# Prompt attention of a sparse-attention layer: head pairs in row halves of TensorE, values stationary, normalised weights

## The chip, the core and the metric

One core of one Trainium2 chip runs the whole program as one launch. The metric is the device time of one execution, in microseconds. The engines work in parallel and meet at semaphores: PE (matrix products into eight PSUM banks of 128 x 512 f32), DVE (vector), ACT (activations), POOL (GpSimd, SBUF only) and SP (here an issuer of DMAs).

## What is computed

One inference step of two layers, a convolution mixer and then sparse attention, for a prompt of 512 tokens and a sample group of 8 sequences with 8 tokens. The change lies in the attention of the prompt group. Cut to that:

```
q, kv, gates, z = nsa_project(x, w_in)           # 16 heads of 64 in 4 groups; gates = sigmoid; z of 1024 columns
kc, vc, ksb, vsb = branch_keys(...)              # compressed keys and values, blocks for selection
o_cmp = masked_softmax(q @ kc) @ vc
o_sel = masked_softmax(q @ k of the selected blocks) @ v
o_win = masked_softmax(q @ kw) @ vw              # causal, window of 512
o = gates0 * o_cmp + gates1 * o_sel + gates2 * o_win
y = (o * silu(z)) @ w_out
```

The prompt has 512 tokens, that is 8 blocks of 64 of which 16 may be selected, and the window is 512: for the prompt, both the selected and the window branch are plain causal attention over 512 tokens, with their own keys and values. Queries have two index parts: head pair `m` holds heads of two groups `g2` in rows 0 to 63 and 64 to 127 of the tile `qT[:, m]`.

## The kernel before, in words

All stages run one after another on the same engines, each engine with its own instruction list, and semaphores set the order. Around the change:

- **Projection.** `x` lies transposed in `xT`. PE makes the kv columns token-major (L432 for four tiles of 128 tokens, L442 for the 64 sample tokens, in column halves of the array that are added afterwards), then q channel-major (L1688: 128 products of 288 tokens, evicted half by ACT at L954, half by DVE at L1249), then z token-major as kv is (L432, L442; ACT takes the sigmoid at L967, DVE multiplies at L1257, and for the sample tile adds the halves first, L1260 to L1264), then the gates (L422). Weights stream through a ring of eight slots filled by SP (`ring_in`, `ring_used`).
- **Turned keys.** Transposes of keys (L1712, L1716) and of the sample rows of z (L1719); SP waits for the sixth of these before it loads 16 early pages.
- **Compressed branch.** Its result is gated and lies in `att` (four query tiles, token-major).
- **Attention of the two other branches.** 128 units: one head, one query tile `i` (of 128 tokens), one branch `br`; 32 units make a loop pass, there are four passes. POOL copies the queries of one head into `qs` with zeros in the other half of the rows (L787), so a product always has 128 rows (L1782, width (i+1)*128). DVE adds the causal mask and takes the negated maximum (L1359), ACT takes the exponential and its sum (L1004), PE transposes the result in blocks of 128 (L1796), ACT copies them out of PSUM (L1012), and PE multiplies with `probT` stationary and 64 value columns moving (L1806). DVE makes 1/sum times the gate (L1346, L1353) and adds the scaled result to `att` (L1368).
- **End of the stage.** DVE multiplies `att` by `zr` (L1375), PE turns it (L412), ACT and DVE copy it out (L401), and the semaphore `oT_ps` lets SP, POOL and DVE begin the sample group: its first scores are L1877, its queries are staged by POOL at L797, its key transposes are L1869, and its value products (L1848) work in column halves.

Of the kernel before, what the change touches and what calls it, by code (L numbers as in the profile page):

```python
# [78 lines left out]
UNITS = [(g2, i, br, c) for c in range(2) for g2 in range(2) for i in range(TP // P) for br in range(2)]  # L79
# [21 lines left out]
def build_program(nc, x_prompt, x_sample, state_conv, cache_kv, cache_win, page_table,  # L101
# [4 lines left out]
    with ctx:  # L106
# [81 lines left out]
        zr = at(154, TT * DM).rearrange("p (t n) -> p t n", t=TT)  # L188
        gates = at(174, TT * 48).rearrange("p (t h j) -> p t h j", t=TT, j=3)
        ktp = at(175, 4 * TP).rearrange("p (s g n) -> p s g n", s=2, g=2)  # L190
        sig = at(186, 2 * 512).rearrange("p (c n) -> p c n", c=2)
# [15 lines left out]
        qs = [at(k, 2 * TP).rearrange("p (g n) -> p g n", g=2) for k in (186, 70)]  # L207
        prob = at(74, 3 * 512).rearrange("p (c n) -> p c n", c=3)
        probT = at(80, 2 * 512).rearrange("p (c n) -> p c n", c=2)
# [103 lines left out]
        zz_ps = sem("zz_ps")  # L313
        zz_sum = sem("zz_sum")
        zz_sg = sem("zz_sg")
        zz_ev = sem("zz_ev")
# [27 lines left out]
        u_pt = sem("u_pt")  # L344
        u_pv = sem("u_pv")
        u_fo = sem("u_fo")
        qs_ready = sem("qs_ready")
        oz_ready = sem("oz_ready")
        oT_ps = sem("oT_ps")
# [17 lines left out]
        oT_ev = [sem(f"oT_ev{w}") for w in range(2)]  # L367
# [145 lines left out]
        def _(sp):  # L513
# [106 lines left out]
            sp.wait_ge(kt_ps, 6)  # L620
# [24 lines left out]
            sp.wait_ge(oz_ready, 4)  # L645
            sp.wait_ge(oT_ps, 4)
# [22 lines left out]
        def _(pool):  # L669
# [102 lines left out]
            for c in range(2):  # L772
                for g2 in range(2):
                    ch.mark(pool.memset(qs[c][(1 - g2) * HD:(2 - g2) * HD, g2], 0.0))
            pool.wait_ge(pool_s, ch.base + ch.n)
# [4 lines left out]
            for gp in range(2):  # L780
                with pool.Fori(0, 2) as it:
                    for c in range(2):
                        blk = it * 2 + (gp * 4 + c)
                        pool.wait_ge(u_sc, blk * 16 + 16)
                        for g2 in range(2):
                            h = slice(g2 * HD, (g2 + 1) * HD)
                            pool.tensor_copy(qs[c][h, g2], qT[h, bass.ds(blk, 1), 0:TP].rearrange("p m t -> p (m t)")  # L787
                                             ).then_inc(qs_ready, 1)


            pool.wait_ge(oT_ps, 4)
            pool.wait_ge(qs_ready, 16)
# [23 lines left out]
        def _(act):  # L816
# [139 lines left out]
            with act.Fori(0, 2) as it:  # L956
                for t in range(TT):
                    n = ROWS[t]
                    if t < TT - 1:
                        act.wait_ge(zz_ps, it * 4 + (t + 1))  # L960
                        v = bank[t][:, :]
                    else:
                        act.wait_ge(zz_sum, it * 2 + 2)
                        v = zr[0:n, t, bass.ds(it * 512, 512)]

                    act.wait_ge(zz_ev, it * 5 + (t + 4 + (t == 0)))
                    act.activation(sig[0:n, t % 2], v, ACT.Sigmoid).then_inc(zz_sg, 1)  # L967
# [10 lines left out]
            act.wait_ge(kt_ps, 6)  # L978
            act.copy(zts.rearrange("p m n -> p (m n)"), bank[1][:, :]).then_inc(kt_ev_a, 1)
# [15 lines left out]
            for gp in range(2):  # L995
                with act.Fori(0, 2) as it:
                    g0 = it * 32 + gp * 64
                    for u in range(33):
                        if u < 32:
                            n = (UNITS[u][1] + 1) * P  # L1000
                            act.wait_ge(u_mx, g0 + (u + 1))
                            if u >= 3:
                                act.wait_ge(u_tp, g0 + (u - 2))
# [488 lines left out]
        def _(pe):  # L1492
# [320 lines left out]
            for w in range(2):  # L1813
                pe.wait_ge(oT_ev[w], 4)
# [140 lines left out]
```

## Time and profile before

| | us |
|---|---|
| median of 3 runs (1584.46 to 1587.1) | 1585.61 |
| the profiled execution | 1588.21 |
| its span | 1586.6 |
| PE busy, of the span | 1448.8 |
| DVE, ACT, POOL busy | 946.5, 354.4, 519.7 |
| mean granted clock of TensorE | 0.958 |

A busy PE counts the time in which some product is under way; products overlap in it, so the busy time of a group is less than its count times its mean. An f32 product appears as two records (two passes over its columns), a transpose as one. The clock is given as a share of 2.4 GHz; its lower level is 1.2 GHz, a share of 0.5.

### The profile page before, as it was taken

How to read it: one execution, taken by the hardware profiler on the slowest of the kernel's cores; microseconds unless marked ns; L12 is line 12 of the kernel's file. 1: busy time of each engine (PE TensorE's matmuls, PEld its weight loads, DVE VectorE, ACT ScalarE, POOL GpSimd, SP SyncE). 2: the span in 40 equal slices, each digit the busy share in tenths (PEclk: the TensorE clock that was granted, in tenths of full speed). 3: DMA queues.
4: the chain of work that ended last, by engine and by line, in shares of the span. 5: the costliest groups of instructions: out<-in, count | busy, mean ns of one | idle time of the engine just before them, and what ended most of it. 6: DMA issues, size and time to landing. Idle time of an engine off the chain costs nothing.

```text
span 1586.6 us, 23308 instructions
## 1 busy us (share of the span) xinstructions
PE 1448.8 (91%) x7469; PEld 1016.4 (64%) x7469; DVE 946.5 (60%) x1998; ACT 354.4 (22%) x832; POOL 519.7 (33%) x626
## 2 busy tenths in 40 slices
PE   3999999998799979998999999879998979999897
PEld 3777777776544457877644764667787756666642
DVE  0799999999595488786411001256565754555435
ACT  1222211111230011111000001216675633333200
POOL 0366666674562158885000000030000034333100
PEclk9999999999899999999999999689999989999889
DMA  5133331355314145655022632011000056554611
GB/s 156 43 89 89 88 89 45 88 172 217 81 62 159 46 115 169 170 162 179 0 79 53 179 70 55 4 57 56 1 1 1 1 181 200 187 188 158 153 40 47
DMA packets 154668, 156.00 MB, mean 98 GB/s; under 512 B 46630, under 2 KB 131081, under 8 KB 154377
## 3 DMA queue, kind: packets, MB, share of 16 engines
q1 hardware_dynamic: 134470, 99.79, 21.5%
q0 software_dynamic: 16384, 50.35, 10.3%
q10 hardware_dynamic: 3720, 4.73, 0.9%
q8 instruction: 44, 0.72, 0.2%
q14 instruction: 50, 0.41, 0.1%
HBM read 148.02 MB, written 16.38 MB: 104 GB/s over the span
## 4 chain that ended last, share of the span: by engine, by line
PE 59%; DVE 20%; POOL 10%; issue 6%; DMA 2%; ACT 1%; POOLq 0%; SPq 0%; DVEq 0%; ACTq 0%
DVE bank L1101 13%; POOL arena L743 9%; PE bank L432 9%; PE bank L1521 8%; PE bank L1782 5%; PE bank L1806 4%; PE bank L1688 4%; PE bank L1569 4%; PE bank L1921 4%; PE bank L1588 3%; PE bank L1848 3%; PE bank L1892 3%; PE bank L1796 2%; PE bank L1869 2%; DMA arena<-in_x_sample_dram 1%
## 5 line engine op out<-in xcount | busy, mean ns | idle before, releaser
L1521 PE MATMUL bank<-arena 128*128 128x288 f32 x1536 | 381.3, 408 | 8.1 <-DVE arena L1086 8.1
L1521 PEld LDWEIGHTS bank<-arena 128*128 128x128 f32 x1536 | 290.4, 191 | 87.1 <-issue 9.4
L1101 DVE SCALAR_TENSOR_TENSOR bank<-arena,bank 128x512 f32<-128x512 f32 x448 | 296.4, 750 | 0.0
L743 POOL DMA_INDIRECT arena<-in_cache_kv_dram,arena x128 | 156.3, 1221 | 114.5 <-PE bank L1591 44.4
L432 PE MATMUL bank<-arena 128*128 128x512 f32 x320 | 140.0, 595 | 1.2 <-DVE arena L1249 1.1
L432 PEld LDWEIGHTS bank<-arena 128*128 128x128 f32 x320 | 60.0, 190 | 80.3 <-issue 78.9
L693 POOL TENSOR_TENSOR arena<-arena 128x248 f32<-128x248 f32 x128 | 82.1, 680 | 78.9 <-ACT arena L846 78.1
L809 POOL DMA_DIRECT2D arena<-in_cache_kv_dram x128 | 71.7, 560 | 98.5 <-issue 98.5
L1782 PE MATMUL bank<-arena 128*128 128x128 f32 (+3 forms) x256 | 100.1, 479 | 1.6 <-DVE arena L1319 1.6
L757 POOL MEMSET arena<- 128x1024 f32 x1 | 1.0, 952 | 295.3 <-ACT arena L982 295.3
L1174 DVE STREAM_TRANSPOSE arena<-arena 128x1024 f32<-128x1024 f32 x64 | 73.9, 1212 | 37.6 <-DMA arena<-in_cache_kv_dram,arena 37.6
L1806 PE MATMUL bank<-arena 128*128 128x64 f32 x640 | 86.7, 268 | 0.0
L1806 PEld LDWEIGHTS bank<-arena 128*128 128x128 f32 x640 | 82.6, 194 | 2.9 <-issue 0.6
L1892 PE MATMUL bank<-arena 128*128 128x512 f32 x160 | 78.3, 614 | 0.0
L700 POOL TENSOR_TENSOR arena<-arena 128x1024 f32<-128x1024 f32 (+1 forms) x64 | 76.3, 1192 | 5.0
L1004 ACT ACTIVATE arena<-bank,arena 128x128 f32<-128x128 f32 (+3 forms) x128 | 67.5, 528 | 46.2 <-DVE arena L1359 45.9
L1627 PE MATMUL bank<-arena 128*128 128x256 f32 x256 | 61.7, 397 | 10.8 <-DVE arena L1174 10.7
L1569 PE MATMUL bank<-arena 128*128 128x512 f32 x128 | 58.4, 616 | 11.1 <-issue 11.1
L1796 PEld LDWEIGHTS bank<-arena 128*128 128x128 f32 x320 | 41.9, 145 | 39.8 <-issue 21.8
L1796 PE MATMUL bank<-arena 128*128 128x128 f32 x320 | 58.2, 280 | 8.1 <-ACT arena L1004 8.1
L1359 DVE CUSTOM_DVE_ANT_0 bank<-bank,arena 128x128 f32<-128x128 f32 (+3 forms) x128 | 63.6, 501 | 0.8 <-DVE arena L1319 0.8
L1848 PE MATMUL bank<-arena 128*64 128x32 f32 (+2 forms) x1472 | 59.6, 235 | 4.4 <-DMA arena<-in_cache_kv_dram 4.4
(254 smaller groups left out, 2126.1 us busy)
## 6 DMA issues: line engine op xcount, KB each, us to landing
arena<-in_conv_w_in_dram SPq DMA_DIRECT2D x48, 512.0 KB, 5.3
arena<-in_cache_kv_dram SPq DMA_DIRECT2D x128, 128.0 KB, 2.5
arena<-in_cache_kv_dram POOLq DMA_DIRECT2D x128, 128.0 KB, 3.0
arena<-in_nsa_w_in_dram SPq DMA_DIRECT2D x64, 128.0 KB, 2.4
arena<-in_cache_win_dram SPq DMA_DIRECT2D x16, 512.0 KB, 4.3
out_dram<-in_cache_win_dram SPq DMA_DIRECT2D x1, 8064.0 KB
arena<-in_nsa_w_in_dram SPq DMA_DIRECT2D x24, 256.0 KB, 3.8
arena<-in_conv_w_out_dram SPq DMA_DIRECT2D x16, 256.0 KB, 6.2
```

Source lines behind the costliest of these rows:

```text
L432: ins = pe.matmul(bank[t][:, :], lhs(k, t), ring[:, k], start=k == 0, stop=k == KT - 1)
L693: ch.mark(pool.tensor_tensor(terms[:, :, n, 0:TAPS], ups[c][:, :, n:n + TAPS], pars[:, ct:ct + 1, 0:TAPS].broadcast_to([P, NB, TAPS]), ALU ...
L700: ch.link(pool.tensor_tensor(flat[:, :, 0:half], flat[:, :, 0:half], flat[:, :, half:2 * half], ALU.add))
L743: pool.indirect_dma_start(xc[b % 2][:, j, i], None, token_rows, bass.IndirectOffsetOnAxis(row_ids[:, col:col + 1], 0)).then_inc(xc_in[b % ...
L1101: ch.mark(dve.scalar_tensor_tensor(op if k == TAPS - 1 else part, src, w, part, ALU.mult, ALU.add))
L1521: last = pe.matmul(bank[pair + h][:, 0:HALF], w[:, k], xT[:, k, h * HALF:(h + 1) * HALF], start=k == 0, stop=k == KT - 1)
L1569: last = pe.matmul(bank[t][:, :], y[:, c, t * P:(t + 1) * P], ring[:, c % RING], start=c == 0, stop=c == CT - 1)
L1782: pe.matmul(bank[u % 3][:, 0:n], qs[c][:, g2, i * P:(i + 1) * P], ktp[:, br, gp, 0:n], start=True, stop=True).then_inc(u_sc, 1)
L1796: last = pe.transpose(bank[3 + u % 2][:, k * P:(k + 1) * P], prob[:, u % 3, k * P:(k + 1) * P], ident)
L1806: last = pe.matmul(bank[5 + v % 3][:, 0:HD], probT[:, v % 2, k * P:(k + 1) * P], kvr[:, k, col:col + HD], start=k == 0, stop=k == i)
L1848: last = pe.matmul(bank[5 + g // 2][o:o + HD, 0:32].rearrange("p (q r) -> p q r", q=TS), v[:, g * HD:(g + 1) * HD], rhs, start=n == 0 and ...
L1892: last = pe.matmul(s_bank[n][:, :], qb[:, c, g], ktb[n % 2][:, g], start=g == 0, stop=g == 1)
```

## The change

Attention is done for a pair of heads at once, in 64 units of two heads each.

- `qs` goes: each head's product reads its own 64 rows of `qT` and of `ktp`, one in the upper and one in the lower row half, into two banks.
- The order of units is head pair, then branch, then query tiles 0, 2, 1, 3 (widths 128, 384, 256, 512). Loops are written out.
- The weights of a unit are scaled by gate/sum before they are transposed: DVE makes both heads' factors at once, POOL scales `prob` in place (`u_gs`, `u_sw`).
- The transposed weights of the first head are copied out by ACT, of the second by DVE.
- In the value product the values are stationary (64 columns) and the transposed weights move (128 columns); the two heads write the upper and lower half of one bank, which collects both branches of all four tiles. Before the first unit of a pair PE adds the compressed part `att` into that bank, by a product with the identity. The result is already channel-major; DVE multiplies it by `zT` into `oT`.
- z is projected as q is, channel-major, in four passes of one loop; ACT alone evicts it, with Silu. The transposes of `zr` and of `att` go, and so do the eight for the sample rows of z.
- SP, POOL and DVE wait for `u_fo` at 8 instead of `oT_ps`; SP waits for `kt_ps` at 5 instead of 6; `prob` has four slots of two heads instead of three of one.

```diff
-UNITS = [(g2, i, br, c) for c in range(2) for g2 in range(2) for i in range(TP // P) for br in range(2)]
+UNITS = [(m, i, br) for m in range(8) for br in range(2) for i in (0, 2, 1, 3)]
...
@@ SP @@
-            sp.wait_ge(kt_ps, 6)
+            sp.wait_ge(kt_ps, 5)
...
-            sp.wait_ge(oz_ready, 4)
-            sp.wait_ge(oT_ps, 4)
+            sp.wait_ge(u_fo, 8)
@@ POOL @@
+            for u in range(NU):
+                n = (UNITS[u][1] + 1) * P
+                k = u % 4 * 2
+                pool.wait_ge(u_gs, u + 1)
+                for g2 in range(2):
+                    if u or g2:
+                        pool.wait_ge(u_sw, 2 * u + g2)
+                    pool.tensor_scalar(prob[:, u % 4, g2, 0:n], prob[:, u % 4, g2, 0:n], ust[:, 24 + k + g2:25 + k + g2], None,
+                                       ALU.mult).then_inc(u_sw, 1)
@@ ACT @@
+                for r in range(GRP):
+                    for h in range(2):
...
+                        act.activation(zT[:, bass.ds(it * 4 + r, 1), h * HALF:(h + 1) * HALF].rearrange("p m t -> p (m t)"),
+                                       bank[2 * r + h][:, 0:HALF], ACT.Silu).then_inc((q_ev_a, q_ev_v)[h], 1)
...
+            for u in range(NU + 2):
+                if u < NU:
+                    n = (UNITS[u][1] + 1) * P
+                    k = u % 4 * 2
+                    for g2 in range(2):
+                        act.wait_ge(u_mx, 2 * u + g2 + 1)
+                        if u >= 4:
+                            act.wait_ge(u_tp, 2 * (u - 4) + g2 + 1)
+                        act.activation(prob[:, u % 4, g2, 0:n], bank[u % 2 * 2 + g2][:, 0:n], ACT.Exp, scale=-1.0,
+                                       bias=ust[:, k + g2:k + g2 + 1], accum_out=ust[:, 8 + k + g2:9 + k + g2]).then_inc(u_ex, 1)
+                if u >= 2:
+                    v = u - 2
+                    n = (UNITS[v][1] + 1) * P
+                    act.wait_ge(u_tp, 2 * v + 1)
+                    if v >= 2:
+                        act.wait_ge(u_pv, v - 1)
+                    act.copy(probT[v % 2][0][:, 0:n], bank[4][:, 0:n]).then_inc(u_pt[0], 1)
@@ DVE @@
+            for u in range(NU + 3):
+                if u < NU:
+                    n = (UNITS[u][1] + 1) * P
+                    k = u % 4 * 2
+                    for g2 in range(2):
+                        dve.wait_ge(u_sc, 2 * u + g2 + 1)
+                        b = bank[u % 2 * 2 + g2][:, 0:n]
+                        dve.tensor_tensor_reduce(b, b, wide[:, TP - n:TP], -1.0, BIG, ALU.add, ALU.min, ust[:, k + g2:k + g2 + 1]
+                                                 ).then_inc(u_mx, 1)
+                if 1 <= u <= NU:
+                    m, i, br = UNITS[u - 1]
+                    k = (u - 1) % 4 * 2
+                    head = m // GRP * 8 + m % GRP
+                    dve.wait_ge(u_ex, 2 * u)
+                    ch.link(dve.reciprocal(ust[:, 16 + k:18 + k], ust[:, 8 + k:10 + k]))
+                    dve.tensor_tensor(ust[:, 24 + k:26 + k], ust[:, 16 + k:18 + k], gates[:, i, head:head + 5:4, 1 + br], ALU.mult
+                                      ).then_inc(u_gs, 1)
+                if 2 <= u < NU + 2:
...
+                    dve.wait_ge(u_tp, 2 * v + 2)
+                    if v >= 2:
+                        dve.wait_ge(u_pv, v - 1)
+                    dve.tensor_copy(probT[v % 2][1][:, 0:n], bank[5][:, 0:n]).then_inc(u_pt[1], 1)
+                if u >= 10 and (u - 2) % 8 == 0:
+                    m = (u - 10) // 8
+                    dve.wait_ge(u_pv, 8 * m + 8)
+                    dve.tensor_tensor(oT[:, m, 0:TP], bank[6 + m % 2][:, :], zT[:, m, 0:TP], ALU.mult).then_inc(u_fo, 1)
@@ PE @@
+            def scores(u):
+                m, i, br = UNITS[u]
+                n = (i + 1) * P
+                if u >= 2:
+                    pe.wait_ge(u_ex, 2 * u - 2)
+                for g2 in range(2):
+                    h = slice(g2 * HD, (g2 + 1) * HD)
+                    pe.matmul(bank[u % 2 * 2 + g2][:, 0:n], qT[h, m, i * P:(i + 1) * P], ktp[h, br, m // GRP, 0:n],
+                              start=True, stop=True).then_inc(u_sc, 1)
+
+            def turn(u):
+                i = UNITS[u][1]
+                for g2 in range(2):
+                    pe.wait_ge(u_sw, 2 * u + g2 + 1)
+                    if u:
+                        pe.wait_ge(u_pt[g2], u)
+                    for k in range(i + 1):
+                        last = pe.transpose(bank[4 + g2][:, k * P:(k + 1) * P], prob[:, u % 4, g2, k * P:(k + 1) * P], ident)
+                    last.then_inc(u_tp, 1)
+
+            def add_values(u):
+                m, i, br = UNITS[u]
+                out = bank[6 + m % 2]
+                if u % 8 == 0:
+                    if m >= 2:
+                        pe.wait_ge(u_fo, m - 1)
+                    for t in range(4):
+                        pe.matmul(out[:, t * P:(t + 1) * P], att[:, t, m].rearrange("p g d -> p (g d)"), ident,
+                                  start=t == 0, stop=False)
+                for g2 in range(2):
+                    pe.wait_ge(u_pt[g2], u + 1)
+                for k in range(i + 1):
+                    for g2 in range(2):
+                        col = (3 + 2 * br) * 256 + (m // GRP * 2 + g2) * HD
+                        last = pe.matmul(out[g2 * HD:(g2 + 1) * HD, i * P:(i + 1) * P], kvr[:, k, col:col + HD],
+                                         probT[u % 2][g2][:, k * P:(k + 1) * P], start=False, stop=br == 1 and i == 3 and k == i)
+                last.then_inc(u_pv, 1)
+
+            for u in range(NU + 3):
+                if u < NU:
+                    scores(u)
+                if 2 <= u < NU + 2:
+                    turn(u - 2)
+                if u >= 3:
+                    add_values(u - 3)
```

## Rows read from the trace of the kernel before

**Rows 1.** Stretches: length, busy by PE, PEld, DVE, ACT, POOL; clock, DMA share, GB/s.

```profile
1006.30:1022.00 15.70, 15.51 (x72) 14.11 (x72) 0.00 (x0) 1.00 (x5) 0.00 (x0) 0.53 0.00 1
...
1060.00:1070.00 10.00, 6.66 (x24) 4.95 (x24) 5.80 (x11) 1.17 (x2) 2.70 (x6) 0.83 0.24 79
...
1117.00:1166.00 49.00, 45.83 (x296) 36.75 (x295) 29.55 (x160) 31.59 (x96) 2.46 (x4) 0.93 0.00 1
...
1400.00:1450.00 50.00, 45.63 (x509) 31.95 (x507) 28.47 (x93) 18.18 (x37) 17.23 (x32) 1.00 0.62 200
```

**Rows 2.** Groups by line, 850 to 1300 us, the attention loop's three on PE.

```profile
L1782 PE MATMUL bank<-arena 128*128 128x128 f32 (+3 forms) x256 | 100.1, 479 | 1.6 <-DVE arena L1319 1.6
L1806 PE MATMUL bank<-arena 128*128 128x64 f32 x640 | 86.7, 268 | 0.0
...
L1796 PE MATMUL bank<-arena 128*128 128x128 f32 x320 | 58.2, 280 | 8.1 <-ACT arena L1004 8.1
```

**Rows 3.** Chain that ended last, in order of time: start, length, what.

```profile
876.24 62.33 PE bank L1688 x256
...
939.62 13.99 PE bank L432 x32
...
1001.01 1.92 PE bank L442 x8
...
1006.28 15.54 PE bank L422 x72
...
1069.59 0.69 DVE arena L1319
...
1135.82 0.70 PE bank L1782 x2
...
1143.90 0.84 PE bank L1806 x8
...
1146.94 0.70 PE bank L1782 x2
...
1261.04 0.94 PE bank L1806 x8
...
1271.67 0.71 PE bank L1877 x4
...
1277.21 0.87 PE bank L1869 x8
```

**Rows 4.** Groups by shape (with a count), and instructions in order of time.

```profile
L954 ACT ACTIVATE arena<-bank 128x288 f32 x8 | 3.3, 411 | 59.8 <-PE bank L1688 59.8
...
L1359 DVE CUSTOM_DVE_ANT_0 bank<-bank,arena 128x512 f32<-128x512 f32 x32 | 22.4, 700 | 0.0
...
L1359 DVE CUSTOM_DVE_ANT_0 bank<-bank,arena 128x128 f32<-128x128 f32 x32 | 9.4, 302 | 0.8 <-DVE arena L1319 0.8
...
1136.85 0.15 DVE L1346 RECIPROCAL arena<-arena 128x1 f32<-128x1 f32 x1
...
1137.31 0.57 DVE L1359 CUSTOM_DVE_ANT_0 bank<-bank,arena 128x384 f32<-128x384 f32 x1
...
1137.97 0.58 ACT L1004 ACTIVATE arena<-bank,arena 128x384 f32<-128x384 f32 x1 [0.31 <-DVE arena L1359]
```

**Rows 5.** PE's instructions in order of time, from 949 us.

```profile
948.73 4.88 PE L432 MATMUL bank<-arena 128*128 128x512 f32 x11
953.55 1.94 PE L442 MATMUL bank<-arena 128*64 128x512 f32 x8
955.41 1.13 PE L432 MATMUL bank<-arena 128*128 128x512 f32 x2
```

**Rows 6.** POOL's groups by shape, the whole span.

```profile
L700 POOL TENSOR_TENSOR arena<-arena 128x512 f32<-128x512 f32 x16 | 20.2, 1261 | 1.3
...
L787 POOL COPY arena<-arena 64x512 f32 x16 | 9.8, 613 | 131.8 <-PE bank L1782 130.9 <-POOL arena L778 0.4
...
L778 POOL COPY arena<-arena 128x128 f32<-128x128 f32 x1 | 0.3, 291 | 0.1
```

More of the change, by code:

```diff
@@ L779, in _ @@
             pool.wait_ge(masks_ready, 6)
[L780 to L792, printed above, removed]
+            for u in range(NU):
[7 more added lines that the diff above has]
+                                       ALU.mult).then_inc(u_sw, 1)
+            pool.wait_ge(u_sw, 2 * NU)
+            pool.wait_ge(u_fo, 8)
             def stage_queries(b, c):
@@ L956, in _ @@
             with act.Fori(0, 2) as it:
[L957 to L967, printed above, removed]
+                for r in range(GRP):
+                    for h in range(2):
+                        if r < GRP - 1 or h == 0:
+                            act.wait_ge(q_ps, it * 7 + (14 + 2 * r + h + 1))
+                        else:
+                            act.wait_ge(ring_used, it * RING + (CT + 6 * RING))
+                        act.activation(zT[:, bass.ds(it * 4 + r, 1), h * HALF:(h + 1) * HALF].rearrange("p m t -> p (m t)"),
+                                       bank[2 * r + h][:, 0:HALF], ACT.Silu).then_inc((q_ev_a, q_ev_v)[h], 1)
             for t in range(TT):
@@ L977, in _ @@
                 act.copy(ktp[:, n // 2, n % 2], bank[4 + n][:, :]).then_inc(kt_ev_a, 1)
-            act.wait_ge(kt_ps, 6)
-            act.copy(zts.rearrange("p m n -> p (m n)"), bank[1][:, :]).then_inc(kt_ev_a, 1)
+            act.copy(zts, zT[:, :, TP:TOK]).then_inc(kt_ev_a, 1)
             for st_ in range(2):
@@ L1383, in _ @@
             dve.sem_inc(e_oz, 1)
-            dve.wait_ge(oT_ps, 4)
+            dve.wait_ge(u_fo, 8)
             dve.wait_ge(gr_in, 16)
@@ L1679, in _ @@
             pe.wait_ge(kv_ev, 20)
[L1680 removed]
+            with pe.Fori(0, 4) as it:
                 for k in range(KT):
@@ L1716, in _ @@
                 last = pe.transpose(bank[0][:, n * 64:(n + 1) * 64], kvr[0:64, 4, col:col + P], ident[0:64, 0:64])
-            last.then_inc(kt_ps, 1)
-            for m in range(8):
-                last = pe.transpose(bank[1][:, m * 64:(m + 1) * 64], zr[0:64, 4, m * P:(m + 1) * P], ident[0:64, 0:64])
             last.then_inc(kt_ps, 1)
@@ L1809, in _ @@
-            for t in range(4):
-                transpose_tile(pe, lambda t, k: att[:, t, k].rearrange("p g d -> p (g d)"), t, PAIRS, oT_ps, oT_ev, oz_ready)
-            for w in range(2):
-                pe.wait_ge(oT_ev[w], 4)
-            pe.wait_ge(u_fo, 128 + 3)
+            def scores(u):
[7 more added lines that the diff above has]
+                              start=True, stop=True).then_inc(u_sc, 1)
```

156 lines of the change are left out of this document (13 added, 143 removed).

## The prediction, made before the changed kernel was run

> **What bounds the kernel now.** I read the busy time by stretches first [rows 1]. In the attention loop PE is busy 45.8 of 49 us, ACT 31.6, DVE 29.6, POOL 2.5: PE is at its limit there, at an average clock of 0.93 of full. The groups by line [rows 2] say with what: scores L1782, transposes L1796, value products L1806. The chain that ended last [rows 3] shows how it runs: a block of eight units (one head, four query tiles, two branches) begins at 1135.82, the next at 1146.94, so one head costs 11.1 us; 16 heads make 178 us. The stage runs from 1070.3 (the last DVE copy before it, 1069.59 + 0.69) to 1262.0 (last value products, 1261.04 + 0.94): 191.7 us, so 14 us are loop ends and start. Behind it, the products with zr and the turning of att last to 1271.67, where the sample group's first product starts: 9.7 us with PE mostly idle. Ahead of it the z projection matters: PE starts it at 939.62, leaves it at 1002.9, but waits for the eviction chain of its fifth token tile until 1006.28, then makes the gate product in 15.54 us at a granted clock of 0.53 [rows 1, 3], that is almost all at its lower level of 1.2 GHz: it fell right after that wait.
>
> **Prices of PE.** 16 products of 512 columns take 13.99 us, 0.87 each, and 128 products of 288 columns 62.33, 0.487 each: 1.70 ns a column [rows 3]. Eight transposes take 0.87 us, 0.109 each; four value products with probT stationary and 64 columns moving take 0.84, 0.21 each, more than their 64 columns (0.11): they are bound by loading 128 weight columns in two passes [rows 3].
>
> **Projection and gates.** z is now made as q is: 62.33 us for 128 products instead of 63.3 (939.62 to 1001.01 + 1.92 [rows 3]), and the gap of 1.05 before it (876.24 + 62.33 to 939.62 [rows 3]) goes, since banks 0 and 1 were evicted long before. So z ends at 1000.9. Its evictions are all ACT's, 0.41 us each [rows 4], against 0.487 for PE to fill a bank: ACT keeps pace and the last is out at about 1001.55 (0.16 for the end of a product, two hand-overs of 0.05, 0.41). A table load for Silu is hidden: ACT has nothing else to do for the 27 us of each pass of 31 in which no bank is complete. Only then does the gate product start. It took 15.54 at half but for a few products made before the wait, so 15.7 at half and 7.9 at full. The wait after which the clock fell is gone, which speaks for full; that the clock stayed at half while this product kept PE busy 15.5 of 15.7 us [rows 1] speaks for a fall all the same. I take the middle, 12, to 1013.6 instead of 1021.8. **-8 us** (bounds: all at half -4; all at full, with the transposes and the compression behind it, -17). The eight transposes of zr for the sample group (0.9 us) lay beside DVE's work for kt_ps and xtp and give nothing; SP's wait for kt_ps falls one step earlier, and its 16 page loads with it.
>
> **Attention, work per engine.** Per head pair (8 units of two heads), columns of the scores over the four tiles are 1280 a branch, 2560 in all. *Scores:* heads lie in rows 0-63 and 64-127, so both products can run at once: 2560 x 1.70 = 4.35 us instead of twice that. *Transposes:* 40 as before, 4.36. *Values:* kvr stationary (64 columns), probT moving (128), heads in column halves: 20 pairs x 0.217 = 4.35 if halves overlap. They do in this trace: L442 alternates such halves, and 8 passes of 512 columns take four slots (1.86 us from 953.55 to 955.41, four times 0.43 and some) [rows 5]. Before, 40 x 0.21 = 8.4. *Adding att:* 4 x 0.217 = 0.87. Sum 13.9, against 21.4 before. *Change of shape:* at L442 the first product comes 0.12 after the eleven before it would have ended (11 x 0.427 from 948.73), and the next full one 0.15 after its four slots [rows 5]. I take 0.1 each, since shorter products follow each other here; three a unit, 24 a pair: 2.4. PE 16.3 us per pair, 2.04 a unit.
> The Trainium skill, "TensorEngine Tiling", Key Properties, says that changing the tiling mode drains TensorE. This speaks against 192 changes in this stage. The trace agrees that it costs, 0.12 and 0.15 us; what more it could cost is a rival below.
> DVE: 16 masked minima at 0.29, 0.42, 0.55, 0.69 us by width (0.302 to 0.700 less overlap with the accumulator read) [rows 4]: 7.8; 8 reciprocal-and-gate pairs 0.46 (from the reciprocal at 1136.85 to the next start at 1137.31 [rows 4]): 3.7; 8 copies of bank 5 at 0.20 to 0.60, priced as the minima less their accumulator read: 3.2; the product with zT 0.6. 15.3, or 1.9 a unit; it loses 128 L1368. ACT: exps 0.36 to 0.67 (0.58 for 384, starting 0.09 after the minimum that releases it [rows 4]) and eight copies: 11. POOL gets 128 scalings that no row shows. Its nearest rows have one input and one output: COPY 0.29 (128 wide) and 0.61 (512) [rows 6]; the far bound is a two-input TENSOR_TENSOR, 1.26 for 512. I take the copies, 0.29, 0.40, 0.51, 0.62, plus 0.08 for the wait between two (1.3 for 16 [rows 6]). POOL is then busy 1.1 us a unit.
> The Trainium skill, "GPSIMD Engine Reference", Performance versus the Vector engine, gives 769 ns measured for 512 elements of a tight one-input loop. No run here shows it; by it the sum would be an estimated 6 us more.
>
> **Attention, the chain.** No engine is full, so the hand-overs set the pace. PE's order is scores(u), transposes(u-2), values(u-3); transposes(u-2) need POOL, which needs DVE's gate(u-2), which stands behind minima(u-1). I step through it with these prices, 0.05 a hand-over (an estimate, under the 0.09 above), 0.16 from the end of a product's columns to its result (L1796: 280 ns long [rows 2], 0.109 apart). Widths in order: 128, 384, 256, 512. Minima of unit 3 start at 4.80 us after PE's first score and end 6.18; gate(2) 6.69; POOL 6.74-7.62; transposes(2) end 7.89; values(1) 7.99-8.63; scores(5) 8.73-9.37; minima(5) 9.63-10.73; gate(4) 11.24; POOL 11.29-11.95; transposes(4) 12.11; values(3) 12.21-13.06; scores(7) 13.16-14.01; minima(7) start 14.27. From minima(3) to minima(7): **9.47 us for four units**, 2.37 a unit. The even units fit between. 15 such rounds more bring unit 63 to 146.9; its own tail (minima 1.38, gate 0.5, POOL 1.4, transposes 0.6, copy 0.7, values 1.1 with latency) ends at 152.7; att's additions lie on the chain (0.87 x 8 less some slack, 5 in all at most, I take 2.4), DVE's product lies beside the next scores. A cold clock at the start, which the stage has now (0.93 on average over 49 us [rows 1], about 7 us at half), I count once: 4. Sum **about 160 us instead of 191.7: -31.7.** ACT's new waits (u_tp, four units back) are met long before; behind DVE's wait for u_tp stand the next minima, which wait for the scores anyway. The four loop ends go; I count them in this difference.
>
> **Tail.** After the last values come one product of 512 on DVE (0.7) and POOL's query copy (0.40) that waits for u_fo and was before beside a copy: 1.3 us instead of 9.7. **-8.4.** SP and POOL queues wait for u_fo instead of oT_ps, in the same place relative to the sample group; POOL's 128 scalings stand ahead of nothing else.
>
> **Sum.** 8 + 31.7 + 8.4 = 48.1. The profiled execution took 1588.2 (span 1586.6); the median of the runs is 1585.6, so 1537.5, say 1538 us.
>
> **Rivals.** (a) *POOL is dearer.* At the two-input price a unit's pair costs 0.8 to 2.5 us; the chain through narrow units grows by 0.4 per two units and that through wide ones by 1.1, both to about 5.2: 2.6 to 2.7 a unit, +18 to +23: 1558. For: no row with a scalar operand. (b) *Row halves do not overlap.* Only column halves are shown. Then 0.75 more in each wide round, 32 x 0.75 = +24: 1562. Against: the same pair pattern in columns. (c) *Changes of shape cost the whole drain,* 0.16 + 0.1 instead of 0.1: two of them in the binding chain, +10: 1548. (d) *Chain shorter than I step it:* bound by DVE and PE at 2.04 a unit, -20: 1518. (e) *Slower.* PE at its lower clock in the attention stage because it is no longer full: products, transposes and changes then cost 3.74 us a unit, 239 + 5 us, +52 against before, -16.4 for the rest: 1621. It decides from 3.25 us a unit, with the clock at 1.2 GHz for over 60% of the stage. For: at 1060 to 1070, with PE busy 6.66 of 10, the clock averages 0.83, and the gate product stays at half though PE is busy. Against: from 1400 to 1450, where much of PE's work is transposes and short products at 0.91 busy, it grants 1.00 [rows 1]. (f) *The pairing does nothing it says* (neither halves nor scaling cheaper): near before, 1580.
>
> **Chances.** Forecast 0.52; (a) 0.14; (b) 0.09; (c) 0.10; (d) 0.07; (e) 0.06; (f) 0.02. Range 1520 to 1563: it leaves out (e), (f) and half of (d). Faster by over 0.2% (what the measurement can tell from no change) 0.92, same 0.02, slower 0.06.
>
> **What would show it.** Transposes of a unit released by POOL, scores by ACT or nothing, POOL scalings of 0.3 to 0.6 us; pairs of scores starting within 0.02 us; a block of eight units every 19 to 20 us; the gate product near 12 us; from the last values to the first sample product 1.3 us. Wrong if PE is again 95% busy at full clock (pairs apart), if POOL is busy over 1.6 us a unit, or if the granted clock in the stage is under 0.85.

## The result: 0.5% faster, where 3% was predicted

The changed kernel takes 1577.88 us (median of 6 runs, 1574.8 to 1582.14) against 1585.03 (6 runs, 1582.94 to 1587.1): a ratio of 0.9954, with an interval of 0.9936 to 0.9972. Predicted were 1538, with a range of 1520 to 1563. The profiled execution is the fastest of the six, 1574.8 with a span of 1573.1; the one before was above its median, 1588.2. The two profiles differ by 13.4 us where the medians differ by 7.2; differences between single stretches below are those of the two profiles.

| us | before | after | predicted change | measured |
|---|---|---|---|---|
| first scores of the stage | 1070.3 | 1063.13 | -8 | -7.2 |
| attention stage, to the last value products | 191.7 | 195.5 | -31.7 | **+3.8** |
| from there to the sample group's first product | 9.7 | 1.36 | -8.4 | -8.3 |

Two of three terms came near what was worked out; the large one is missing altogether. The column "before" ends the stage where the prediction did, at 1262.0; by the marks used for "after" (first score product 1070.5, end of the last value product 1262.9) it took 192.4 us and the step behind it 8.8, so the changes are +3.1 and -7.5. And 1.45 of the 7.2 us in the first row lie ahead of everything that was changed: the q product starts at 874.79 instead of 876.24 [rows 3]. The stretches of the changed kernel, columns as in [rows 1]:

```profile
1000.00:1003.00 3.00, 3.00 (x26) 2.78 (x26) 0.00 (x0) 1.03 (x1) 0.00 (x0) 1.00 0.07 14
1003.00:1005.00 2.00, 2.00 (x12) 1.86 (x12) 0.00 (x0) 0.00 (x0) 0.00 (x0) 0.58 0.00 0
1005.00:1015.00 10.00, 10.00 (x46) 9.09 (x45) 0.00 (x0) 0.84 (x4) 0.00 (x0) 0.50 0.00 0
1080.00:1200.00 120.00, 99.21 (x818) 60.15 (x816) 69.98 (x290) 58.75 (x205) 87.18 (x81) 0.99 0.00 1
```

The last of these stretches in the kernel before:

```profile
1080.00:1200.00 120.00, 116.33 (x788) 95.33 (x788) 76.94 (x417) 81.00 (x247) 6.13 (x10) 0.97 0.01 1
```

PE fell from 97% to 83% busy there, and POOL rose from 5% to 73%: 1.1 us a unit was forecast for it (about half of its time), and no engine is full. The groups of the stage by shape (they answer to [rows 2] and [rows 6]) say who waits for whom; behind the arrow stands what ended the idle time:

```profile
L1728 PE MATMUL bank<-arena 128*128 128x128 f32 x320 | 60.3, 299 | 32.1 <-POOL arena L775 30.2 <-ACT arena L995 0.6
...
L775 POOL TENSOR_SCALAR arena<-arena 128x512 f32<-128x512 f32 x32 | 50.1, 1566 | 8.4 <-DVE arena L1315 5.6 <-POOL arena L775 1.3
L775 POOL TENSOR_SCALAR arena<-arena 128x384 f32<-128x384 f32 x32 | 39.9, 1246 | 24.6 <-DVE arena L1315 23.1
...
L775 POOL TENSOR_SCALAR arena<-arena 128x256 f32<-128x256 f32 x32 | 29.6, 925 | 10.1 <-DVE arena L1315 8.6
...
L775 POOL TENSOR_SCALAR arena<-arena 128x128 f32<-128x128 f32 x32 | 19.4, 606 | 13.5 <-DVE arena L1315 10.6 <-POOL arena L775 1.3
```

L775 is the scaling of the weights, L1728 the transposes. The scaling takes 0.61, 0.93, 1.25 and 1.57 us by width, 2.5 ns a column over 0.29; I had taken 0.29, 0.40, 0.51 and 0.62, and as far bound 1.26 for the widest. The chain that ended last (start, length, what; it answers to [rows 3]) shows what it does:

```profile
874.79 123.93 PE bank L1638 x510
999.83 15.25 PE bank L415 x80
...
1145.94 1.58 POOL arena L775
...
1147.60 1.57 POOL arena L775
...
1149.22 0.66 PE bank L1728 x4
1149.88 0.59 PE bank L1745 x8
1150.46 0.63 PE bank L1718 x4
...
1151.46 1.02 PE bank L1745 x16
1152.49 1.11 PE bank L1718 x4
1153.60 0.68 DVE bank L1307
...
1155.30 0.94 POOL arena L775
...
1156.32 0.94 POOL arena L775
...
1157.41 1.58 POOL arena L775
...
1257.53 1.11 PE bank L1745 x16
...
1259.98 0.68 PE bank L1818 x4
```

The form is the predicted one: scaling, transposes, values, scores (L1718), minima (L1307), gate, scaling. But POOL's pair for a wide unit is 3.2 us long, and at 1157.41 it stands right behind the pair of the unit before. From 1145.94 to the same point of the next block, 1169.61, eight units take 23.67 us, 2.96 a unit instead of 2.37; POOL's eight links of that block are 10.7 us of it, 45%. At the two ends: q and z run through in one piece of 123.93 us, and from 1257.53 + 1.11 to 1259.98 there are 1.34 us.

### The profile page after: what moved, and what is told of

It is laid out like the page before. It is cut to its first block, busy times and chain, and to the rows that moved or that the text cites. A ratio compares the mean times of both kernels' runs of the same rounds, so it can differ in the third digit from the quotient of the medians.

```text
span 1573.1 us, 22202 instructions
## 1 busy us (share of the span) xinstructions
PE 1416.5 (90%) x7589; PEld 979.5 (62%) x7589; DVE 920.5 (59%) x1780; ACT 318.0 (20%) x769; POOL 646.0 (41%) x734
## 4 chain that ended last, share of the span: by engine, by line
PE 53%; DVE 21%; POOL 15%; issue 6%; DMA 2%; ACT 1%; POOLq 0%; SPq 0%; DVEq 0%; ACTq 0%
DVE bank L1082 13%; POOL arena L735 9%; PE bank L1471 8%; PE bank L1638 8%; PE bank L425 5%; POOL arena L775 5%; PE bank L1519 4%; PE bank L1862 4%; PE bank L1538 3%; PE bank L1789 3%; PE bank L1833 3%; PE bank L1718 2%; PE bank L1810 2%; PE bank L1745 2%; PE bank L1728 1%
## 5 line engine op out<-in xcount | busy, mean ns | idle before, releaser
L1471 PE MATMUL bank<-arena 128*128 128x288 f32 x1536 | 381.4, 408 | 8.1 <-DVE arena L1067 8.1
L1471 PEld LDWEIGHTS bank<-arena 128*128 128x128 f32 x1536 | 290.5, 191 | 87.1 <-issue 9.4
L775 POOL TENSOR_SCALAR arena<-arena 128x128 f32<-128x128 f32 (+3 forms) x128 | 138.9, 1085 | 56.6 <-DVE arena L1315 48.0
L1638 PE MATMUL bank<-arena 128*128 128x288 f32 x512 | 124.4, 406 | 1.1 <-DVE arena L1222 1.1
L1638 PEld LDWEIGHTS bank<-arena 128*128 128x128 f32 x512 | 97.2, 190 | 28.0 <-issue 1.2
L1307 DVE CUSTOM_DVE_ANT_0 bank<-bank,arena 128x128 f32<-128x128 f32 (+3 forms) x128 | 60.7, 516 | 52.9 <-PE bank L1718 52.9
L1728 PE MATMUL bank<-arena 128*128 128x128 f32 x320 | 60.3, 299 | 32.1 <-POOL arena L775 30.2
L425 PE MATMUL bank<-arena 128*128 128x512 f32 x192 | 84.0, 595 | 0.1
L1728 PEld LDWEIGHTS bank<-arena 128*128 128x128 f32 x320 | 34.5, 144 | 74.2 <-POOL arena L775 72.9
L1833 PE MATMUL bank<-arena 128*128 128x512 f32 x160 | 78.1, 612 | 0.0
L1519 PE MATMUL bank<-arena 128*128 128x512 f32 x128 | 58.5, 616 | 11.1 <-issue 11.1
L425 PEld LDWEIGHTS bank<-arena 128*128 128x128 f32 x192 | 36.0, 190 | 47.6 <-issue 47.1
```

What stands on the lines that cost most here:

```text
L425: ins = pe.matmul(bank[t][:, :], lhs(k, t), ring[:, k], start=k == 0, stop=k == KT - 1)
L775: pool.tensor_scalar(prob[:, u % 4, g2, 0:n], prob[:, u % 4, g2, 0:n], ust[:, 24 + k + g2:25 + k + g2], None, ALU.mult).then_inc(u_sw, 1)
L1471: last = pe.matmul(bank[pair + h][:, 0:HALF], w[:, k], xT[:, k, h * HALF:(h + 1) * HALF], start=k == 0, stop=k == KT - 1)
L1519: last = pe.matmul(bank[t][:, :], y[:, c, t * P:(t + 1) * P], ring[:, c % RING], start=c == 0, stop=c == CT - 1)
L1638: last = pe.matmul(bank[2 * r + h][:, 0:HALF], ring[:, k, r * P:(r + 1) * P], xT[:, k, h * HALF:(h + 1) * HALF], start=k == 0, stop=k == K ...
L1728: last = pe.transpose(bank[4 + g2][:, k * P:(k + 1) * P], prob[:, u % 4, g2, k * P:(k + 1) * P], ident)
```

## Experiments

All are edits of the changed kernel; a ratio is to the kernel before, which ran beside each of them. "Stage" is the time from its first scores to the end of its value products, in the profiled execution (195.5 us in the changed kernel). "The walk" is the prediction's chain, added up link by link. The theories: **P**, POOL's price; **F**, the order of tiles matters through POOL; **G**, the gate product's form makes the clock fall; and, for what remains, **H**, PE's own work is the floor, against **L**, a loop through ACT's copy.

**1. My price put in place.** POOL copies the weights instead of scaling them, which leaves the normalising and gating out; seven single POOL operations 512 wide stand ahead of the stage.

```diff
-pool.tensor_scalar(prob[:, u % 4, g2, 0:n], prob[:, u % 4, g2, 0:n], ust[:, 24 + k + g2:25 + k + g2], None, ALU.mult).then_inc(u_sw, 1)
+pool.tensor_copy(prob[:, u % 4, g2, 0:n], prob[:, u % 4, g2, 0:n]).then_inc(u_sw, 1)
```

> The changed kernel with POOL's 128 scalings replaced by copies in place (the weights stay unscaled, so the selected and window parts are not normalised), and with seven single POOL instructions of 512 columns in its idle time ahead of the stage, to price them. Theory A (the scaling's price on POOL, 0.61 to 1.57 us by width against 0.29 to 0.62 in my sum, is in the chain of every unit and is the whole miss): copies take 0.3 to 0.65, the stage falls from 195 to about 160 us, total near 1543. Rival B (the chain is long for other reasons: changes of shape, waits in PE's order): copies are short as well, but the stage stays above 180 us, total above 1563. Rival C (any POOL instruction costs this much beside a working DVE): the copies take 1.2 us and more at 512 columns inside the stage, the total stays near 1577.

Measured: 1548.67 us, ratio 0.9778 (0.9755 to 0.9801), stage 165.9. The single operations, POOL's instructions in order of time:

```profile
1044.25 1.58 POOL L768 TENSOR_SCALAR arena<-arena 128x512 f32<-128x512 f32 x1
1045.93 1.56 POOL L769 TENSOR_SCALAR arena<-arena 128x512 f32<-128x512 f32 x1
1047.58 1.66 POOL L770 TENSOR_SCALAR arena<-arena 128x512 f32<-128x512 f32 x1
1049.33 1.81 POOL L771 TENSOR_SCALAR arena<-arena 128x512 f32<-128x512 f32 x1
1051.22 1.04 POOL L772 TENSOR_TENSOR arena<-arena 128x512 f32<-128x512 f32 x1
1052.33 0.61 POOL L773 COPY arena<-arena 128x512 f32<-128x512 f32 x1
```

L768 and L769 multiply by a value per row, L770 by a constant, L771 adds one, L772 multiplies by the same value as a broadcast second input. A single scaling is as dear as one in the stage, and so it is with DVE idle (L768, for 1.3 of its 1.58 us) as with DVE at work beside it (L769). So it is the operation's price and not contention. The copies in the stage took 615 ns at 512 and 295 at 128, my figures; with them the stage is 29.6 us shorter.

**2. The scaling on DVE**, behind the gate, in a chain of the same engine.

```diff
-pool.tensor_scalar(prob[:, u % 4, g2, 0:n], prob[:, u % 4, g2, 0:n], ust[:, 24 + k + g2:25 + k + g2], None, ALU.mult).then_inc(u_sw, 1)
...
+w = prob[:, (u - 1) % 4, g2, 0:n]
+dve.tensor_scalar(w, w, ust[:, 24 + k + g2:25 + k + g2], None, ALU.mult).then_inc(u_sw, 1)
```

> The changed kernel with both heads' scaling on DVE, behind the gate product, instead of POOL. Theory A: POOL is out of the chain; DVE gets 0.24 for one more hand-over and two scalings of 0.25 to 0.6 us, so it becomes the bound at 2.6 to 3.0 us a unit: stage 170 to 192 us, total 1553 to 1575. Rival B: no gain, stage at 195 or above.

Measured: 1548.44 us, 0.9777 (0.9759 to 0.9795), stage 166.1, below the range expected. Its group at 512 columns:

```profile
L1310 DVE TENSOR_SCALAR arena<-arena 128x512 f32<-128x512 f32 x32 | 14.1, 484 | 0.6
```

0.48 us on DVE for the work of 1.57 on POOL.

**3. Still on POOL, in the other form.**

```diff
-pool.tensor_scalar(prob[:, u % 4, g2, 0:n], prob[:, u % 4, g2, 0:n], ust[:, 24 + k + g2:25 + k + g2], None, ALU.mult).then_inc(u_sw, 1)
+pool.tensor_tensor(prob[:, u % 4, g2, 0:n], prob[:, u % 4, g2, 0:n], ust[:, 24 + k + g2:25 + k + g2].broadcast_to([P, n]), ALU.mult).then_inc(u_sw, 1)
```

> The changed kernel with POOL's scaling written as a product of two tensors, the factor repeated along the columns. The single such instruction took 1.04 us at 512 columns where the scaling takes 1.57. Theory A: 0.5 us less for each wide half, 0.2 for a narrow one, so the loop of four units shortens by 2 x 2 x 0.35 = 1.4 us a pair of loops at most: stage near 178 us, total near 1560. If the instruction costs in place what the scaling does: 1577.

Measured: 1551.77 us, 0.979 (0.9769 to 0.9811), stage 168.8, where 178 was expected; 1041, 827, 613 and 399 ns at 512, 384, 256 and 128 columns.

**4. The dear scaling kept, one unit more between it and its user** (turn(u-3), values u-4); the copies on ACT and DVE move with it.

```diff
-                if 2 <= u < NU + 2:
-                    turn(u - 2)
-                if u >= 3:
-                    add_values(u - 3)
+                if 3 <= u < NU + 3:
+                    turn(u - 3)
+                if u >= 4:
+                    add_values(u - 4)
```

> The changed kernel, scaling still on POOL, but PE transposes unit u-3 and multiplies unit u-4 in the step in which it makes the scores of u (before: u-2 and u-3); the copies on ACT and DVE move likewise. POOL is busy 139 of the 195 us of the stage, so it has room. Theory A (its price counts because it lies in the loop of hand-overs from minima to scores two units later): with one unit more of room the loop holds and POOL itself is the bound, 2.17 + 0.18 = 2.35 us a unit, stage near 158 us, total near 1542. Rival E (what counts is POOL's total work or its slowing of the others): stage above 185 us, total above 1568.

Measured: 1549.53 us, 0.9778 (0.9755 to 0.98), stage 169.3, where 158 was expected. POOL is as dear as before (1564 ns at 512) and still busier:

```profile
1080.00:1200.00 120.00, 107.25 (x951) 69.84 (x948) 82.26 (x341) 68.27 (x237) 102.79 (x95) 1.00 0.01 2
```

So **P holds**: a cheap scaling, one on another engine, or one with a unit more of room all recover 26 to 29 us. The price hurt as latency in the chain, not as a full engine: in experiment 4 POOL is busy 86% of the time and the stage is 26 us shorter. But all four end at 166 to 169, where the walk gave 160.

**5. One head on DVE, the other on ACT** (ACT's part of the edit).

```diff
...
+                    w = prob[:, v % 4, 1, 0:n]
+                    act.wait_ge(u_gs, u)
+                    act.mul(w, w, ust[:, 25 + v % 4 * 2:26 + v % 4 * 2]).then_inc(u_sw[1], 1)
```

> The changed kernel with head 0 scaled by DVE and head 1 by ACT, none by POOL. Theory A: DVE 2.4 to 2.6 us a unit, ACT 1.9, chain 2.4: stage near 162 us, total near 1546. Rival B (chain long for other reasons): stage above 180 us, total above 1563.

Measured: 1562.43 us, 0.9866 (0.9847 to 0.9885), stage 180.9; the expectation missed. A piece of its chain:

```profile
1104.68 0.36 ACT arena L979 x2
...
1105.34 0.20 ACT arena L979
1105.54 0.40 ACT arena L986
1105.94 0.38 ACT arena L993
...
1106.45 0.63 PE bank L1730 x4
```

Exponentials (L979), scaling (L986) and copy (L993) follow each other on ACT, and the transposes wait for the last of them. ACT was busy only 80 of 120 us. This was the first sight of theory L.

**6 to 8. The tiles in their natural order.**

```diff
-UNITS = [(m, i, br) for m in range(8) for br in range(2) for i in (0, 2, 1, 3)]
+UNITS = [(m, i, br) for m in range(8) for br in range(2) for i in (0, 1, 2, 3)]
```

With the changed kernel otherwise as it is:

> The changed kernel with query tiles in rising order 0, 1, 2, 3. The split version gained 8 us by this order. By my chain the sum over a pair is the same: within 3 us of 1577.9. Rival D' (narrow and wide in turn costs, since every hand-over pairs the work of one engine on a wide tile with that of another on a narrow one, and the longer of both counts each time): 8 us or more below 1577.9.

Measured: 1594.82 us, 1.006 (1.0039 to 1.0082): **slower than the kernel before**, stage 214.0, which neither side of the expectation had. POOL's instructions and the stretch:

```profile
1111.18 2.58 POOL L775 TENSOR_SCALAR arena<-arena 128x384 f32<-128x384 f32 x2 [0.78 <-DVE arena L1315]
1113.93 3.22 POOL L775 TENSOR_SCALAR arena<-arena 128x512 f32<-128x512 f32 x2 [0.17 <-POOL arena L775]
```

```profile
1111.18:1117.15 5.97, 4.38 (x26) 2.64 (x25) 1.78 (x9) 2.07 (x8) 5.61 (x4) 0.69 0.00 1
1080.00:1200.00 120.00, 100.38 (x724) 61.07 (x724) 61.58 (x257) 52.45 (x180) 77.94 (x72) 0.87 0.01 1
```

The two widest pairs stand behind each other, 5.8 us of POOL. But PE does not stand still for them: it is busy 4.38 of those 5.97 us, and over the whole stage it is idle 36.8 us, against 33.6 with narrow and wide in turn. What differs is the clock, which averages 0.87 here: 54.6 us of the stage are at 1.2 GHz, against 17.1. With every us at 1.2 GHz counted as half a one, the two stages are an estimated 186.7 and 187.0 us: the clock alone can account for the 18.5 us between them, though this is an upper bound, as POOL's work takes the same time at either clock. Why it falls more often in this order no run shows.

With the split of experiment 5:

> As the split version, but query tiles in rising order 0, 1, 2, 3 instead of 0, 2, 1, 3. By my chain the two orders have the same sum over a head pair, so the total is within 3 us of the split version. Rival D (the alternation of narrow and wide tiles is what lets the pipeline hide its hand-overs): 8 us or more slower than the split version.

Measured: 1554.53 us, 0.9822 (0.9786 to 0.9857), stage 174.0: 8 us better than in turn, the other way round than with POOL and than either side had expected. With DVE scaling:

> Both halves scaled by DVE, query tiles in rising order. In the changed kernel the rising order cost 17 us: POOL had 384 and 512 one after the other, 5.8 us of scaling in a row, PE stood still for it and its clock was at half for 55 us of the stage. Theory F (the order matters because it sets how POOL's dear scalings fall): with no POOL in the loop the order matters by less than 4 us, total 1545 to 1553. Rival D (alternation as such helps or hurts by its own): 8 us or more away from 1548.4 on either side.

Measured: 1546.11 us, 0.9751 (0.9725 to 0.9777), stage 164.1, against 1548.44 in turn. So the turn of narrow and wide is worth 17 us where POOL scales and nothing that can be told where DVE does: **F holds** in that sense. That the waits for POOL bring the clock down is argued and not shown.

**9. Gates channel-major.** The 48 gate columns become the stationary side and the tokens move, in 16 products of 288 (32 records); a sigmoid, five transposes and two copies put the result back.

```diff
-                token_product(pe, x_tile, k, ring[:, k, 0:48], 48, k == 0, k == KT - 1, lambda t: None, g_ps).then_inc(ring_used, 1)
+                for h in range(2):
+                    last = pe.matmul(bank[h][0:48, 0:HALF], ring[:, k, 0:48], xT[:, k, h * HALF:(h + 1) * HALF],
+                                     start=k == 0, stop=k == KT - 1)
...
```

> The changed kernel with the gates made channel-major: the 48 weight columns are stationary and 288 tokens move (16 products), then the sigmoid, five transposes and two copies. Theory G (the clock falls in the gate product because that product, 48 columns for each load of 128, hardly uses the array, though PE is busy): the products take 16 x 0.487 = 7.8 us at full clock, the clock stays up, and the key transposes and the compression behind them run at full too: 7 us for the product and 4 us behind it, total near 1567. Rival (the clock falls at this place whatever PE does, for instance after the short wait ahead of the product): product 12 us or more, total 1573 or above.

Measured: 1569.42 us, 0.99 (0.9881 to 0.992), 8.5 less than the changed kernel. Its gate product by group, and the stretch:

```profile
L1654 PE MATMUL bank<-arena 128*48 128x288 f32 x32 | 7.9, 406 | 0.6 <-ACT arena L954 0.6
```

```profile
1000.00:1007.00 7.00, 7.00 (x31) 3.53 (x30) 0.00 (x0) 0.88 (x1) 0.00 (x0) 1.00 0.03 6
```

7.9 us instead of 15.25, at the full 2.4 GHz, though PE is as busy as before: **G holds**. Whether the short moving side or the full weight loads bring the clock down was not separated. The old form, before its clock fell:

```profile
999.83:1003.30 3.47, 3.47 (x28) 3.25 (x28) 0.00 (x0) 1.20 (x1) 0.00 (x0) 1.00 0.06 12
```

28 of its 80 records take 3.47 us; at that rate all 80 would take an estimated 9.9. So about 5 of the 7.3 us are the clock, and 2 the form at the same clock, although the columns that move are 9216 instead of 3840, counted by records: the 80 short records had a full weight load each (PEld busy 9.09 of 10 us in the third stretch of after), the 32 long ones one of 48 columns. The Trainium skill, "TensorEngine Tiling (Array Packing)", When to Use Tiling, advises a swap of the two sides, together with column tiling, when the moving side has 64 columns or fewer. The swap alone was tried here, and the trace agrees: 7.3 us less, an estimated 2 of them at the same clock.

**10. What remains.** DVE scaling and one unit deeper:

> Both halves scaled by DVE and one unit more between scores and transposes. DVE's work is 16 minima, 8 factors with two hand-overs, 16 scalings of 0.25 to 0.45, 8 copies: 20 us a head pair. Theory A: the loop is no bound any more, DVE is, 2.5 us a unit: stage near 162, total near 1545, little better than without the step (1548). If PE's gaps between changes of shape are the bound: no change at all, 1548.

Measured: 1550.65 us, 0.9779 (0.9756 to 0.9803), stage 168.1: no gain over experiment 2's 166.1. With the gates turned, DVE scaling:

> Both halves scaled by DVE and the gates channel-major: the two gains should add, since they lie in different stages: 1548.4 less what the turned gates bring in the changed kernel, near 1538.

Measured: 1536.69 us, 0.9693 (0.9676 to 0.971), stage 165.9. And POOL in the cheap form, deeper, gates turned:

> Scaling on POOL as a product of two tensors, one unit more between scores and transposes, gates channel-major. Four versions so far, whatever their scaling costs and wherever it lies, end with a stage of 166 to 169 us, PE busy 107 to 108 of 120. Theory H (that floor is PE: 2.24 us a unit of streaming and changes of shape at 0.15 to 0.2 each instead of my 0.1, plus short waits for DVE): again 164 to 169 us though no engine but PE is above 70%. Rival (each had its own bound): below 158 us. Total near 1540 by H, below 1532 by the rival.

Measured: 1538.71 us, 0.9699 (0.9683 to 0.9716), stage 167.7, as H had it. Depth bought nothing here either (168.8 in experiment 3). The chain of this last kernel speaks against it:

```profile
1091.00 1.11 PE bank L1733 x4
1092.11 0.68 DVE bank L1312
...
1093.46 0.09 ACT arena L992
...
1094.33 0.16 ACT arena L1000
...
1094.62 0.85 PE bank L1743 x6
1095.47 0.37 PE bank L1760 x4
1095.84 0.90 PE bank L1733 x4
```

Scores (L1733), minima (L1312), both exponentials (L992), then ACT's copy of an earlier unit's turned weights (L1000), which is queued behind them, then the transposes (L1743) that need the bank it empties, values, scores. A round is closed without POOL, and one more unit of distance moves the copy along with it. Eight units take 20.23 us (1091.00 to 1111.23).

**11. The copy ahead of the exponentials**, otherwise as the last one; PE's work is unchanged.

```diff
             for u in range(NU + 3):
+                if u >= 3:
+                    v = u - 3
...
+                    act.copy(probT[v % 2][0][:, 0:n], bank[4][:, 0:n]).then_inc(u_pt[0], 1)
                 if u < NU:
...
-                if u >= 3:
-                    v = u - 3
...
-                    act.copy(probT[v % 2][0][:, 0:n], bank[4][:, 0:n]).then_inc(u_pt[0], 1)
```

> e13 with one order changed: ACT copies the first head's turned weights of unit u-3 ahead of the two exponentials of unit u instead of behind them. Loop theory (exps, then the copy queued behind them, then the transposes that wait for its bank, values, scores, minima): e13 goes round it in 9.67 us per four units, PE's own work is 4 x 2.24 = 8.96; the copy then is no longer late and 16 x 0.7 = 11 us go: 1528 us, PE's transposes no longer wait for ACT (12.4 us of such waits in 120 us of e13). PE theory (PE's own work and its changes of shape are the floor): within 2 us of e13, 1537 to 1541.

Measured: **1520.09 us, 0.9596 (0.9568 to 0.9624)**, stage 149.0, the fastest version of all and better than both kernels. In the stretch PE, which was busy 107.52 of 120 us, is now full:

```profile
1080.00:1200.00 120.00, 119.46 (x1066) 78.40 (x1065) 90.75 (x375) 78.05 (x262) 77.35 (x108) 1.00 0.01 2
```

and the chain is PE's alone:

```profile
1090.07 0.85 PE bank L1733 x4
1090.92 0.59 PE bank L1743 x4
1091.51 0.81 PE bank L1760 x12
...
1098.24 0.89 PE bank L1753 x8
...
1099.50 0.85 PE bank L1733 x4
...
1108.03 0.85 PE bank L1733 x4
```

Eight units take 17.96 us. 8 x (20.23 - 17.96) = 18.2 is nearly all of the 18.6 us gained (in the stage 18.7). I had expected 11, because I had priced only the half block without the additions (L1753), and the other half loses more. **L holds, H falls** as an account of the remainder; PE's own work is the bound only from here on, at 2.245 us a unit.

**12, 13. The same order where DVE scales**, at the first depth and one unit deeper.

> e12 (DVE scales, gates turned) with the same order on ACT, the copy of unit u-2 ahead of the exponentials of unit u. Here DVE is busy 109 of 120 us and its chain of minima, gate and scaling leads to the transposes. Loop theory: less gain than in the deeper version, since the transposes of u-2 now release the copy that stands before exp(u): 3 to 8 us, 1529 to 1534. PE theory: 1535 to 1539. If the exponentials now wait for the transposes: slower than e12, over 1540.

> DVE scales, one unit more between exponentials and transposes, gates turned, copy first. Against e14 it differs in who scales: DVE is then busy 109 of 120 us at the old pace and would be full at 2.27 us a unit. Loop theory: gain over e12 of 4 to 10 us, 1527 to 1533, behind e14 by up to 5 because DVE becomes the bound. PE theory: 1536 to 1540, as the deeper version without the change (e8) stood to e1.

Measured: 1535.64 us, 0.9702 (0.9669 to 0.9735), stage 163.4, not to be told from experiment 10's 1536.69 and inside what had been expected by H; and 1532.83 us, 0.9673 (0.9641 to 0.9704), stage 159.0. The stretch of the second:

```profile
1080.00:1200.00 120.00, 115.28 (x1000) 73.63 (x996) 113.75 (x456) 75.41 (x249) 0.00 (x0) 1.00 0.01 2
```

DVE is busy 113.75 of 120: here DVE, which has the scalings too, is nearly full. It ends 12.7 us behind experiment 11, where at most 5 were expected. So of the kernels that were run, only the one with all three reaches 149.0: a cheap scaling on POOL, the depth and the order. Whether it needs all three is not shown: the order was tried neither with the cheap scaling on POOL at the first depth nor with the dear one, and why the first depth gains nothing where DVE scales was not followed up.

## Why the prediction was wrong

**The step that failed** is the term of POOL: "POOL gets 128 scalings that no row shows [...] I take the copies, 0.29, 0.40, 0.51, 0.62". They took 0.61 to 1.57 us. The reason given for the copy's price (one input and one output) was wrong, and so was the far bound: I took the two-input operation (1.26) as the dearest that a one-input one could be. POOL was busy 2.2 us a unit (138.9 in the stage), over the 1.6 that the prediction gave as a sign of being wrong. The step "the even units fit between" failed with it: at 1157.41 the wide unit's pair waits for the narrower one's, and both lie on the chain. With my price in place (experiment 1) the kernel takes 1548.7 us, inside the range and 11 from the forecast; the stage falls from 195.5 to 165.9. Of those 29.6, at most 5 are clock: 10.3 us less of the stage are at half speed (17.1 and 6.8). The Trainium skill, "GPSIMD Engine Reference", Performance versus the Vector engine, has 769 ns for 512 elements of a tight one-input loop. That is little nearer than my 0.62 us: 1566 ns were measured for this operation, and the measurement decides.

**Rival (a)**, POOL dearer, had the right place and mechanism and a price from the wrong bound: 2.6 to 2.7 us a unit and 1558 us, measured 2.96 and 1578. The total came near rival (f), "the pairing does nothing", for none of its reasons. **Rival (e)**, slower through the clock, was not the case with this order, but is what the natural one looks like: 54.6 us of the stage at 1.2 GHz and 1594.8 us.

**The chain.** Its links were right (transposes released by POOL, gate behind the minima). One was left out: ACT's copy behind two exponentials, on the bank of the transposes. I wrote of ACT only that its new waits "are met long before" and counted its busy time, 11 us per eight units. The walk gave 160; with my POOL price the stage is 165.9; without the late copy and with one unit more, 149.0. Only (d) had something below the walk, with PE at 2.04 us a unit.

**PE's prices.** Row halves do overlap: four records of 512 columns take 1.06 to 1.11 us where two after each other would be 1.7, so (b) is out. A change of shape costs more than the 0.1 I took: a pair of 128-column scores takes 0.42 and not 0.22, two transposes 0.37 and not 0.22, two value products 0.37 and not 0.22. That is 0.15 to 0.2 each, 0.5 a unit instead of 0.3, and PE's work 2.245 instead of 2.04. The Trainium skill, "TensorEngine Tiling (Array Packing)", Key Properties, says that a change of tiling mode drains TensorE. The trace agrees that each change costs. Rival (c) had this size, with its 0.26 an upper end. In the changed kernel these prices lie on the chain with POOL's pairs: from 1149.22 four transposes take 0.66 us instead of 0.44 and four value products 0.59 instead of 0.43.

**Projection and gates**: -8 forecast, -7.2 measured, but by errors that cancel. The z product ended 2 us earlier than worked out (998.7), of which 1.45 were there before q began, and the gate product took 15.25 instead of 12. Counted from the start of q the gain is 5.7 to 5.9, so that -7.2 comes so near is in part luck. The gate product starts at full clock, without the wait that I held to be the cause (PE idled 2.38 us there before and 0.64 now), and the clock falls under it at 1003.3 while PE is busy without a gap. So the fall did not need the wait; it went away with another form of the product (experiment 9).

**Tail**: 1.3 forecast, 1.36 measured. The prediction ended the old stage at 1262.0, where its chain leaves the products, and not at 1262.9, where they end; that moves 0.9 us from one term to the other. **DVE and ACT**: the minima take 0.32 to 0.72 us and the exponentials 0.36 to 0.68, as priced; the copies of bank 5 take 0.29 to 0.69 where I took 0.20 to 0.60.

## What to carry to other kernels

An operation that no row shows is not priced by its number of inputs: on POOL, run it once alone, in each form that does the same work, before a chain is laid through it; and ask how long it is as a link, since 73% busy was enough to set the pace. In a software pipeline, write down each engine's queue for one round with the banks its parts free: a short copy behind two long operations cost 18.6 us, and moving it ahead cured that where another unit of depth had done nothing. A narrow moving side with full weight loads is worth turning round even in the middle of a busy stretch: 8.5 us here for one product.

## What the runs showed of the hardware that was not expected

- In f32 over 128 rows, POOL's TENSOR_SCALAR with a value per row costs 2.5 ns a column (1566 ns at 512), more than a TENSOR_TENSOR with a broadcast second input (1.67 ns a column, 1041) or with a full one (1261 [rows 6]), and 2.5 times a copy (615). With a constant it took still longer, 1.66 us (multiply) and 1.81 (add) in one instruction of each, with DVE at work beside them. DVE takes 484 ns for the value per row.
- The granted clock can fall to 1.2 GHz while PE is busy without a gap, under products of 48 moving columns (at 1003.3); with the sides swapped it stayed at 2.4 GHz through all 7.9 us.
- Row halves of f32 products overlap as column halves do, and a change between such shapes costs 0.15 to 0.2 us (a pair of 128-column scores takes 0.42 instead of 0.22).
- The same sum of POOL work in another order of widths cost 17 us; PE was idle for nearly as long (36.8 and 33.6 us), but 54.6 us of the stage instead of 17.1 were at 1.2 GHz.
